# Norm sums in four strips of 65 columns, root and reciprocal on the strips, and an identity that spreads the result

### What is the reference?

```python
def _rms(x, g):
    x32 = x.astype(jnp.float32)
    y = x32 * lax.rsqrt(jnp.mean(x32 * x32, axis=-1, keepdims=True) + RMS_EPS)
    return (y * g.astype(jnp.float32)).astype(x.dtype)

def _half_ffn(h, g_pre, g_post, w_gate, w_up, w_down):
    u = _rms(h, g_pre)
    f = (jax.nn.silu(u @ w_gate) * (u @ w_up)) @ w_down
    return h + 0.5 * _rms(f, g_post)
```

### Which lines change?

The sums of a group go out compact: four matmuls with a weight of ones [128, 32] each take a quarter of the 260 tokens (`QS` = 65) and write the same 65 columns of four strips of 32 partitions. Root and reciprocal then work on 128 x 65 in place of 128 x 260. A new step `widen` brings the result back to all partitions: its weight is one column of the identity, of a row in strip s, broadcast to 128 columns; its moving operand is `rinv` [128, 65]; four such matmuls write columns 128 to 387 of the same PSUM bank, and DVE's scalings read the factor from there. Two semaphores are new, `rinv_made` (DVE to PE) and `rinv_wide` (PE to DVE, on which DVE waits behind its reciprocal). Two `drain`s of DVE go from each of `u_scale` and `h_of`.

Orders change too. In the first hand-over and the second, the sums of group 1 stand behind items 0 and 1 of the second chunk and no longer within item 0. At the start the identity is loaded ahead of the first weights, DVE scales group 0 ahead of splitting the first weights, and the split of the second chunk (`hi(1)`, `lo(1)`) goes behind the norm of group 1.

```diff
+QS = TG // 4
...
+        def strip_of(s):
+
+            return slice(32 * s, 32 * s + 32), slice(s * QS, (s + 1) * QS)
+
+        def wide_of(sums, g, n=1):
+
+            x = sums[g][:, P:P + TG].rearrange("p (a c) -> p a c", a=1)
+            return x if n == 1 else x.to_broadcast([P, n, TG])
...
                 if g == 0:
+                    sp.dma_start(ident[:], consts[:, 0:P]).then_inc(ident_in, 16)
                     load(0, 0)
...
-                    sp.dma_start(ident[:], consts[:, 0:P]).then_inc(ident_in, 16)
...
-                act.activation(root[:, g, :], src[g][:, 0:TG], ACT.Sqrt, bias=eps[:, 0:1],
+                act.activation(root[:, g, 0:QS], src[g][:, 0:QS], ACT.Sqrt, bias=eps[:, 0:1],
...
             take_root(sum_pre, h_summed, 16, 1)
+            u_top(0, 1)
             hi(1)
-            u_top(0, 1)
...
+            def inverse(roots, g):
+
+                dve.wait_ge(root_made, roots)
+                dve.reciprocal(rinv[:, g, 0:QS], root[:, g, 0:QS]).then_inc(rinv_made, 1)
+                dve.wait_ge(rinv_wide, roots)
+
             def u_scale(q, g):
 
-                dve.wait_ge(root_made, pre_root(q, g))
-                drain()
-                dve.reciprocal(rinv[:, g, :], root[:, g, :])
-                drain()
+                inverse(pre_root(q, g), g)
                 for s in range(4):
                     part = (slice(None), slice(2 * s, 2 * s + 2), tg(g))
-                    dve.tensor_tensor(f[part], h[part], rinv[:, g:g + 1, :].to_broadcast([P, 2, TG]),
-                                      ALU.mult).then_inc(hn_made, 1)
+                    dve.tensor_tensor(f[part], h[part], wide_of(sum_pre, g, 2), ALU.mult).then_inc(hn_made, 1)
...
+            u_scale(0, 0)
             lo_by_halves(0, 1)
-            u_scale(0, 0)
             u_low(0, 0)
-            lo(1)
             u_scale(0, 1)
             u_low(0, 1)
+            lo(1)
...
                     pe.wait_ge(h_sq, 16 * q + 8 * g + t + 1)
-                    pe.matmul(sum_pre[g][:, 0:TG], ones[:], sqh[t % 4], start=t == 0,
-                              stop=t == KD - 1).then_inc(h_summed, 1)
+                    for s in range(4):
+                        rows, cols = strip_of(s)
+                        mm = pe.matmul(sum_pre[g][rows, 0:QS], ones[:, 0:32], sqh[t % 4][:, cols], start=t == 0,
+                                       stop=t == KD - 1)
+                    mm.then_inc(h_summed, 1)
...
+            def widen(sums, g, roots):
+
+                pe.wait_ge(rinv_made, roots)
+                for s in range(4):
+                    one_row = ident[:, 32 * s:32 * s + 1].to_broadcast([P, P])
+                    mm = pe.matmul(sums[g][:, P + s * QS:P + (s + 1) * QS], one_row, rinv[:, g, 0:QS], start=True,
+                                   stop=True)
+                mm.then_inc(rinv_wide, 1)
...
+                widen(sum_pre, 0, pre_root(q, 0))
                 keep_clock(7)
                 pe.wait_ge(lo_made, n + 1)
                 u_item(n % 2, 0, r, q, midway=lambda: sum_out(q - 1, 1))
                 u_item(n % 2, 1, r, q)
+                widen(sum_post, 1, post_root(q - 1, 1))
                 pe.wait_ge(lo_made, n + 2)
-                u_item((n + 1) % 2, 0, r + 1, midway=lambda: sum_h(q, 1))
+                u_item((n + 1) % 2, 0, r + 1)
                 u_item((n + 1) % 2, 1, r + 1)
+                sum_h(q, 1)
+                widen(sum_pre, 1, pre_root(q, 1))
...
                             u_item(c, b, r0 + c, None if c else q)
+                            if (c, b) == (0, 1):
+                                widen(sum_pre, 1, pre_root(0, 1))
...
                 down_item(0, 2, r1 + 1, KC - 2, sums=p)
+                widen(sum_post, 0, post_root(p, 0))
                 down_item(0, 3, r1 + 1, KC - 2)
...
             sum_h(0, 0)
+            pe.wait_ge(ident_in, 16)
+            widen(sum_pre, 0, pre_root(0, 0))
             sum_h(0, 1)
...
             wo_item(DNS - 2, 2, sums=True)
+            widen(sum_post, 0, post_root(1, 0))
             wo_item(DNS - 2, 3)
...
             sum_out(2, 1)
+            widen(sum_post, 1, post_root(2, 1))
```

More of the change, by code:

```diff
@@ L208, in step_program @@
         root_made = sem("root_made")
+        rinv_made = sem("rinv_made")
+        rinv_wide = sem("rinv_wide")
         hi_half = sem("hi_half")
@@ L896, in h_of @@
             def h_of(p, g, between=None):
-                dve.wait_ge(root_made, post_root(p, g))
-                drain()
-                dve.reciprocal(rinv[:, g, :], root[:, g, :])
-                drain()
+                inverse(post_root(p, g), g)
                 for s in range(4):
                     part = f[:, 2 * s:2 * s + 2, tg(g)]
-                    dve.tensor_tensor(part, part, rinv[:, g:g + 1, :].to_broadcast([P, 2, TG]), ALU.mult)
+                    dve.tensor_tensor(part, part, wide_of(sum_post, g, 2), ALU.mult)
                 if between is not None:
@@ L1218, in sum_h @@
                     pe.wait_ge(h_sq, 16 * q + 8 * g + t + 1)
-                    pe.matmul(sum_pre[g][:, 0:TG], ones[:], sqh[t % 4], start=t == 0,
-                              stop=t == KD - 1).then_inc(h_summed, 1)
+                    for s in range(4):
[3 more added lines that the diff above has]
+                    mm.then_inc(h_summed, 1)
             def sum_out(p, g):
                 pe.wait_ge(acc_added, out_at(p, DNS - 1, 2 * g + 1) + 1)
-                pe.matmul(sum_post[g][:, 0:TG], ones[:], acc[:, g, :], start=True, stop=True).then_inc(post_summed, 1)
+                for s in range(4):
+                    rows, cols = strip_of(s)
+                    mm = pe.matmul(sum_post[g][rows, 0:QS], ones[:, 0:32], acc[:, g, cols], start=True, stop=True)
+                mm.then_inc(post_summed, 1)
+            def widen(sums, g, roots):
+                pe.wait_ge(rinv_made, roots)
+                for s in range(4):
+                    one_row = ident[:, 32 * s:32 * s + 1].to_broadcast([P, P])
+                    mm = pe.matmul(sums[g][:, P + s * QS:P + (s + 1) * QS], one_row, rinv[:, g, 0:QS], start=True,
+                                   stop=True)
+                mm.then_inc(rinv_wide, 1)
             def keep_clock(n):
```

### Where does the old version spend its time?

How to read it: one execution, slowest core, us unless ns; L and a number is a source line. 1 busy time by engine, 2 the same in 40 slices (tenths; PEclk the granted TensorE clock), 3 DMA queues, 4 the chain that set the end, 5 groups by cost and what they waited for, 6 DMA issues and landing times.

```text
span 1320.2 us, 24589 instructions
## 1 busy us (share of the span) xinstructions
PE 1279.9 (97%) x10532; PEld 1236.2 (94%) x10532; DVE 598.2 (45%) x934; ACT 401.6 (30%) x660; POOL 5.2 (0%) x31
## 2 busy tenths in 40 slices
PE   6999999999998999999999999999899999999996
PEld 5999999999998999888888889998899999999995
DVE  6342434332338413544557732768634243432335
ACT  6222122212224432333335533235422222222221
POOL 0000000000000000000000000000000000000000
PEclk9999999999999999999999999999999999999998
DMA  5122222222222133102122266131132222222211
GB/s 195 65 95 95 95 95 95 89 69 106 97 88 78 65 130 104 64 33 81 49 97 82 89 195 229 65 118 62 46 99 92 95 95 95 95 87 89 89 57 65
DMA packets 30218, 123.14 MB, mean 93 GB/s; under 512 B 4442, under 2 KB 12658, under 8 KB 18418
## 3 DMA queue, kind: packets, MB, share of 16 engines
q1 hardware_dynamic: 30146, 122.09, 27.0%
HBM read 115.39 MB, written 6.67 MB: 92 GB/s over the span
## 4 chain that ended last, share of the span: by engine, by line
PE 91%; DVE 5%; ACT 2%; DVEq 1%; issue 1%; DMA 1%; SPq 0%; ACTq 0%
PE bank L1194 27%; PE bank L1195 27%; PE bank L1196 27%; PE bank L1380 2%; PE bank L1342 1%; PE bank L1219 1%; DVE w_lo L863 1%; PE bank L1438 1%; PE bank L1421 1%; PE bank L1368 1%; PE bank L1428 1%; ACT w_hi L528 1%; DVEq L857 1%; DMA raw<-w_stream 1%; DVE f L904 1%
## 5 line engine op out<-in xcount | busy, mean ns | idle before, releaser
L1194 PE MATMUL bank<-u_hi,w_hi 128*128 128x260 f32 x2144 | 616.5, 288 | 12.5 <-DVE u_lo L892 12.5
L1195 PE MATMUL bank<-u_lo,w_hi 128*128 128x260 f32 x2144 | 606.7, 283 | 0.0
L1196 PE MATMUL bank<-u_hi,w_lo 128*128 128x260 f32 x2144 | 606.2, 283 | 0.0
L1194 PEld LDWEIGHTS bank<-u_hi,w_hi 128*128 128x128 f32 x2144 | 404.9, 189 | 28.6 <-issue 26.1
L1196 PEld LDWEIGHTS bank<-u_hi,w_lo 128*128 128x128 f32 x2144 | 405.2, 189 | 0.0
L1195 PEld LDWEIGHTS bank<-u_lo,w_hi 128*128 128x128 f32 x2144 | 404.9, 189 | 0.1
L528 ACT ACTIVATE w_hi<-raw 128x2048 fp32r<-128x2048 f32 x87 | 166.2, 1911 | 314.6 <-PE bank L1196 314.5
L863 DVE TENSOR_TENSOR w_lo<-raw,w_hi 128x2048 fp32r<-128x2048 f32 x51 | 116.8, 2290 | 217.9 <-ACT w_hi L528 201.3
L1194 PE MATMUL bank<-hid_hi,w_hi 128*128 128x260 f32 x704 | 199.4, 283 | 0.0
L1195 PE MATMUL bank<-hid_lo,w_hi 128*128 128x260 f32 x704 | 199.0, 283 | 0.0
L1196 PE MATMUL bank<-hid_hi,w_lo 128*128 128x260 f32 x704 | 198.8, 282 | 0.0
(11 more groups left out here) (185 smaller groups left out, 1124.4 us busy)
## 6 DMA issues: line engine op xcount, KB each, us to landing
raw<-w_stream SPq DMA_DIRECT2D x90, 1024.0 KB, 4.9
raw<-w_stream SPq DMA_DIRECT2D x8, 768.0 KB, 4.4
h<-x_t SPq DMA_DIRECT2D x8, 260.0 KB, 5.8
y_t<-h SPq DMA_DIRECT2D x8, 260.0 KB, 2.6
slot_a<-vb_pool SPq DMA_DIRECT2D x8, 256.0 KB, 4.1
ka_t<-k_a SPq DMA_DIRECT2D x2, 520.0 KB, 3.0
kb_t<-k_b SPq DMA_DIRECT2D x2, 520.0 KB, 2.7
va_o<-v_a SPq DMA_DIRECT2D x2, 512.0 KB, 3.6
```

What stands on the lines that cost most here:

```text
L1194: pe.matmul(out_of(b), w, hi_x, start=first, stop=False)
L1195: pe.matmul(out_of(b), w, lo_x, start=False, stop=False)
L1196: return pe.matmul(out_of(b), v, hi_x, start=False, stop=last)
```

### How fast was the old version?

| | |
|---|---|
| three runs | 1321.62, 1324.83, 1325.42 us; median 1324.83 |
| the profiled execution | 1322.02 us, of which 1320.2 us are the span |
| busy share of the span | PE 97%, PEld 94%, DVE 45%, ACT 30%, POOL 0% |
| mean granted clock of PE | 0.993 of full speed |
| chain that ended last | PE 91%, DVE 5%, ACT 2%, all else 2% |

### What did the forecast say?

PE, busy 97% of the span, was taken as the bound. Start +1.1, hand-overs -0.6 and -3.05, end -0.2, clock +3.5 made +0.75 on 1322.02, so 1322.8, moved to 1323.5 us; range 1318 to 1328.5.

### Did it help?

The edit hardly moved the run time (+0.26%).

The changed kernel takes 1326.85 us (median of 20 runs, 1324.13 to 1330.31), the kernel before 1322.71 (median of 20 runs beside them, 1319.83 to 1327.15): a ratio of 1.0026, with a 95% interval of 1.0016 to 1.0036. It is slower by 0.26%; the means of the two sets lie 3.4 us apart, the medians 4.1. The prediction's 1323.5 was to be no change; the range of 1318 to 1328.5 holds the median. The profiled execution of the changed kernel took 1324.13 us, 2.1 more than that of before. It was the fastest of its 20, so its trace shows only a part of the loss.

A forecast was written before the change was run, and what follows sets the result against it.

The forecast's parts named there:

- the passes' 0.87: Each spread on PE: eight loads of a 128-column weight, 0.87 us; by columns alone 0.43, kept as the bound.
- 0.28 less: A norm sum of one tile on PE: 0.33 us in strips in place of 0.61.
- -0.6: First hand-over without the clock: the product behind the last spread comes 0.6 us earlier, at 434.35.
- -3.05: Second hand-over: product behind the last spread 3.05 us earlier, at 934.55, of which 1.56 is half clock in the sums.
- 0.8 and 1.95 us earlier: The eight sums of group 0 end this much earlier at the first and second hand-over.
- 1.75: Hand-overs, the eight sums behind items 0 and 1: 1.75 us, four squares ready, four at ACT's pace.
- 0.97: Hand-overs, the last spread: 0.97 us, made of 0.87 for the matmuls and 0.1 for steps between engines.
- Before, 33 products stood between the sums and it; now none do.: Product behind each hand-over's last spread: PE has little to do, clock falls at both, 1.75 us each, +3.5 together.
- +1.1: Start: half clock in the first two items and the product of 29.71 coming 1.85 later, net 1.1 us lost.
- Strips don't hold the clock: Rival: clock also falls in the sums ahead of 413.94 and 915.02, four falls, 10.0 us; 1330 us; chance 0.13.
- The clock holds: Rival: no half clock behind the last spread at both hand-overs, 3.5 us off, 1320 us; chance 0.20.
- the spread is cheap: Rival: each spread takes 0.43 us in place of 0.87, giving 1.3 at each hand-over; 1320 us; chance 0.10.

The follow-up runs named there:

- e8: e2 with both the edits of e5 and e6 (earlier spread at the start, five unread matmuls ahead of the hand-over sums): 1316.27 us, 0.9937 of before.
- e10: e8 with the hand-overs' spread for group 1 behind the first norm moved within item 1, three filling matmuls in place of five: 1312.84 us, 0.9924 of before.
- e3: The kernel before with only the hand-over sums of group 1 moved behind items 0 and 1, full-size, no strips or spread: 1327.18 us, 0.25% above before.
- e2: The changed kernel with the hand-over sums of group 1 back within item 0, the spread between items 0 and 1: 1321.72 us, 0.9986 of before.
- e1: The changed kernel plus seven matmuls whose result nobody reads behind the last spread of each hand-over: 1324.95 us, 1.0012 of before.
- e6: e2 with five matmuls whose result nobody reads ahead of the sums of group 1 at both hand-overs: 1319.2 us, 0.9967 of before.
- e9: The kernel before with only the change's order at the start, full-size sums and no spread: 1317.54 us, 0.9955 of before.
- e5: e2 with the start's spread of group 1 behind item 0, no longer behind items 0 and 1: 1317.58 us, 0.9947 of before.
- e7: The kernel before with four matmuls whose result nobody reads ahead of the sums of group 1 at both hand-overs: 1322.73 us, 0.9988 of before.

### Why was the prediction wrong, by its own steps?

**The prices.** Right but one: reciprocal, root, the spread at the passes' 0.87 (0.84 measured) and not the columns' 0.43, scalings at nothing. The one is the single sum, "0.28 less". The two kernels around it:

```profile
416.71 0.28 PE L1196 MATMUL bank<-u_hi,w_lo 128*128 128x260 f32 x1
417.43 0.28 PE L1195 MATMUL bank<-u_lo,w_hi 128*128 128x260 f32 x1
```

```profile
416.79 0.28 PE L1207 MATMUL bank<-u_hi,w_lo 128*128 128x260 f32 x1
417.47 0.29 PE L1206 MATMUL bank<-u_lo,w_hi 128*128 128x260 f32 x1
```

From the last product ahead of the sum to the second behind it there are 0.72 us before and 0.68 now: 0.04 less. Without the 0.24 of two products the sum holds PE for 0.48 and 0.44, where 0.61 and 0.33 were taken. (The single sums of group 0, as that of 397, gain 0.16: from 0.85 to 0.69.) The record of 0.61 had overlapped its neighbours. The Trainium skill ("TensorEngine Tiling", Key Properties) says that a change of tiling mode drains the TensorE; the trace agrees in so far as a sum in strips holds PE for 0.44 us where its columns make 0.13, but no run shows a drain by itself.

**The hand-overs without the clock: the terms that failed.** "-0.6" and "-3.05" came to +0.79 and -1.65, 1.4 too hopeful at each. The steps and their order were right; four sizes were not, and they miss by the same at both places:

- The eight sums of group 0 were to end 0.8 and 1.95 us earlier. The last product behind them starts only 0.47 earlier at the first hand-over (410.08 before, 409.61 now) and 1.57 at the second (911.44 and 913.13, with the mixer's 3.26 taken off). The steps took the end of the last record, 408.21 and 908.86, for the end of PE's work, but the next product had started under that record, at 407.86 and 908.50; strips overlap the next product by 0.07 only. This is 0.33 and 0.38 of the miss.
- The single sum, 0.04 in place of 0.28: 0.24.
- The eight sums behind items 0 and 1 took 2.17 (428.07 to 430.24, and 931.61 to 933.78) in place of "1.75": 0.42. ACT, stopped by its ring of four, starts the fifth square 0.44 behind PE's first strips, four squares take 1.35, and the last strips end 0.38 later.
- The last spread, 1.20 from the reciprocal's end to the scalings in place of the 0.97 for matmuls and steps: 0.23.

Together they are 1.2 and 1.3 of the 1.4; the rest is in smaller differences. The 0.77 us for which the spread of 409.73 waited is not among them, as the steps had this spread in PE's queue, behind the last item. Nor is the 1.05 us of the spread of 421.31, since four squares were ready before PE came; in e8's order that wait costs 0.87 a place, as e10 shows. That the order, not the price, is behind the loss is shown from both sides: e3 has the loss without the spreads, e2 the spreads without the loss.

**The clock at the hand-overs.** Right in kind and place: "Before, 33 products stood between the sums and it; now none do.". Both fell; 2.34 and 1.44 against 1.75 each. e1 shows 2.26 of it at the first.

**The start.** Half clock in the first items was right (9 products in 2.00 us from 18.20), but full pace came at some 22 already (19 in 2.00 us). The first product stood at 18.20, not 19.4, because the constants were there 1.3 us earlier than taken (9.85; 10.87 and 0.25); in e6, with 10.82, it stands at 19.17. The product of 29.71 was to be 1.85 later; it was 0.08 later here and 0.93, 1.08 and 1.68 later in e2, e6 and e1. So "+1.1" fits the 1.2 of several executions, and the -0.09 of the table hides by luck some of what the hand-overs lost. What the prediction did not see is the size of what the queue hid: it called the spread late "behind these two items", and e9 and e5 show 5 us in that place.

**The rivals.** "Strips don't hold the clock" is wrong as put: the granted clock stayed full in the sums ahead of 414.01 and 917.55, and in e6; the time of 1326.85 came about in another way. "The clock holds" fell with the windows, "the spread is cheap" with 0.84.

**The forecast against the median.** The three runs that were shown had a median of 1324.83; 20 have 1322.71. The profiled execution, at 1322.02, was nearer to it than the three. The sum of +0.75 against that execution came to +2.1 in one of the changed kernel, and to 4.1 between the medians. The lucky start is some 1 us of the difference, an estimate from the starts of the seven executions above. The other 19 executions have a mean granted clock of 0.986 to 0.989 against the profiled one's 0.990, which points to more half clock in them; where is not shown.

### What carries over to other kernels?

A step that is cheap on the engine that bounds the kernel is paid for at its place in that engine's queue: read when its input is ready on the other engine and when its turn comes, and put it within an item, not behind it. When work is moved behind other work, see what fills the time after it, since idle time there can cost twice, once as itself and once as half clock: here every wait of 3.28 us that was not filled was followed by it. And a change that is measured as a loss can hold a gain: here three positions in one queue, and three matmuls in a wait, stand between a loss of 3.4 us and a gain of 10 (e10).

### What was not expected of the hardware?

The window of 18.20 shows a granted clock of 1.00 while 9 products take 2.00 us, as at half clock elsewhere: at the start of a trace the pace of the rows is to be trusted, not the column. Filling a wait of some 2 us with matmuls took the half clock away in the compact kernel (e6), which has no idle time over 0.35 us behind it. In the kernel before (e7) half clock then stands behind the next wait, of 1.76 us, where that kernel's own trace has none. Single executions also show half-clock stretches at 538 to 549 us in the mixer (e1, e3, e8), where the changed kernel's trace has full clock; these cost 1.9, 1.4 and 4.5 us and widen what a median of five or six runs can tell. And the loop of one FFN takes 0.8 us more or less in some executions with the same instructions (the changed kernel's FFN 2 in the table, from +3.05 to +2.22); why is open.
